# Five vectors as single rows spread by TensorE, and a later transpose of x, in a streaming encoder layer

**Profile.** The page is one execution under the profiler, slowest core; times in us unless marked ns, Lnnn a source line. Parts: engine busy times, 40 slices in busy tenths (PEclk is TensorE's granted clock), DMA queues, the critical chain, the costliest instruction groups (busy, mean ns, idle before and its releaser), DMA issues.

```text
span 3396.5 us, 51397 instructions; the slowest of 8 cores (3385.8 to 3396.5 us)
## 1 busy us (share of the span) xinstructions
PE 3318.9 (98%) x16664; PEld 1574.1 (46%) x16987; DVE 2449.9 (72%) x4112; ACT 1180.8 (35%) x1936; POOL 120.1 (4%) x185
## 2 busy tenths in 40 slices
PE   6999999999999999999999999999999999999998
PEld 3545444444444444444444444444444444444444
DVE  5267678686877868778686877868687786877742
ACT  5431432414333252332415333241433424233231
POOL 1111010000000000000000000000000000000000
PEclk9999999999999999999999999999999999999999
DMA  9789887666474564646456474654647456464543
GB/s 211 160 170 189 271 171 226 204 169 216 161 234 152 167 212 159 232 149 205 174 167 224 146 233 149 192 191 163 211 162 229 154 167 220 152 204 150 189 146 123
DMA packets 189419, 628.50 MB, mean 185 GB/s; under 512 B 65933, under 2 KB 103877, under 8 KB 135015
## 3 DMA queue, kind: packets, MB, share of 16 engines
q1 hardware_dynamic: 68295, 471.97, 39.9%
q0 software_dynamic: 65200, 137.42, 17.4%
q10 hardware_dynamic: 55664, 15.80, 2.6%
HBM read 586.30 MB, written 64.53 MB: 192 GB/s over the span
## 4 chain that ended last, share of the span: by engine, by line
PE 91%; ACT 3%; DMA 3%; issue 1%; DVE 1%; POOL 0%; DVEq 0%; ACTq 0%; POOLq 0%
PE ps L536 57%; PE ps L816 18%; PE ps L765 6%; PE ps L627 3%; PE ps L736 3%; DMA ring<-w_ffn_in 1%; DMA ring<-w_in 1%; ACT ycsb L1024 1%; ACT RR L864 1%; PE ps L594 1%; PE ps L527 1%; PE ps L727 1%; ACT L1024 1%; PE ps L803 1%; PE ps L696 0%
## 5 line engine op out<-in xcount | busy, mean ns | idle before, releaser
L536 PE MATMUL ps<-hT,ring 128*128 128x512 bf16 (+1 forms) x9616 | 2032.1, 370 | 21.2 <-DMA ring<-w_ffn_in 4.2
L536 PEld LDWEIGHTS ps<-hT,ring 128*128 128x128 bf16 x9792 | 934.6, 98 | 1097.9 <-issue 22.8
L1089 DVE SCALAR_TENSOR_TENSOR acc<-gl,wcol,acc 128x512 f32<-128x512 bf16 x1740 | 1187.0, 742 | 0.0
L816 PE MATMUL ps<-ring,RR 128*128 128x512 bf16 x2710 | 597.8, 379 | 3.4
L864 ACT ACTIVATE RR<-ps 128x512 bf16<-128x512 f32 x374 | 209.1, 579 | 823.5 <-PE ps L536 823.3
L816 PEld LDWEIGHTS ps<-ring,RR 128*128 128x128 bf16 x2772 | 271.2, 98 | 326.8 <-issue 0.3
L1357 DVE TENSOR_TENSOR RR<-ps,RR 128x512 bf16<-128x512 f32 x374 | 245.2, 660 | 239.2 <-PE ps L536 239.1
L844 ACT ACTIVATE junk<-xa 128x1024 bf16<-128x1024 f32 x135 | 142.7, 1057 | 757.8 <-DVE xa L1370 561.5
L864 ACT ACTIVATE RR<-ps,vcol 128x512 bf16<-128x512 f32 x340 | 213.3, 670 | 179.5 <-PE ps L536 179.0
L765 PE MATMUL ps<-ring,hT 128*128 128x512 bf16 x977 | 218.5, 379 | 2.2 <-DVE hT L1316 0.5
L1300 DVE TENSOR_TENSOR hT<-ps,RR 128x512 bf16<-128x512 f32 (+1 forms) x136 | 90.1, 667 | 115.5 <-PE ps L727 115.3
(11 more groups left out here) (126 smaller groups left out, 1739.8 us busy)
## 6 DMA issues: line engine op xcount, KB each, us to landing
ring<-wscr SPq DMA_DIRECT2D x396, 1024.0 KB, 4.9
xst<-xp POOLq DMA_DIRECT2D x15, 2048.0 KB, 24.8
yp<-xa POOLq DMA_DIRECT2D x60, 512.0 KB, 6.6
xa<-xp POOLq DMA_DIRECT2D x15, 2048.0 KB, 14.6
wscr<-ring SPq DMA_DIRECT2D x27, 1024.0 KB, 9.5
ring<-wscr SPq DMA_DIRECT2D x30, 768.0 KB, 4.5
ring<-w_ffn_in POOLq DMA_DIRECT2D x40, 512.0 KB, 14.4
ring<-w_in POOLq DMA_DIRECT2D x16, 512.0 KB, 20.4
```

The lines of the kernel that those rows point to most:

```text
L536: ins = pe.matmul(psf(b, width(m)), lhsT=W[:, kc, w0:w0 + 128], rhs=h[:, kc, cols(m)], start=(kc == 0), stop=(kc == 7))
L816: ins = pe.matmul(psf(b), lhsT=RR[:, j, tcol(m, i)], rhs=W[:, kk, :], start=(j == 0), stop=(j == NJ - 1))
L1089: dve.scalar_tensor_tensor(out=ycsb[:, cc, 0:TP] if k == KW - 1 else a, in0=src, scalar=w, in1=a, op0=ALU.mult, op1=ALU.add).then_inc(s_cv ...
```

**Timings so far.**

| | before |
|---|---|
| times of 3 runs, us | 4022.65, 3457.12, 3401.08 |
| the profiled execution, us | 3398.06 (span 3396.5) |
| spans of the eight cores, us | 3385.8 to 3396.5 |
| TensorE matmul busy | 3318.9 us, 98% |
| VectorE busy | 2449.9 us, 72% |
| ScalarE busy | 1180.8 us, 35% |
| chain that ended last | PE 91%, ACT 3%, DMA 3%, issue 1%, DVE 1% |
| granted TensorE clock, mean of a core | 0.996 to 0.997 |

**Task.**

```python
def layer(x, conv_hist, ...):
    h = rmsnorm(x, g_mix)                       # g_mix: 1024 values, along the row
    z = h @ w_in + b_in                         # 1024 x 4096
    a_lin, a_gate, u, v = z[..., :512], z[..., 512:1024], z[..., 1024:1536], z[..., 1536:2048]
    g_a, g_b = sigmoid(z[..., 2048:3072]), sigmoid(z[..., 3072:4096])
    glu = a_lin * sigmoid(a_gate)
    yc = depthwise_causal(concat([conv_hist, glu]), w_dw, b_dw)      # 31 taps, 512 channels
    y_a = silu(layernorm(yc, ln_a_g, ln_a_b)) @ w_a_out + b_a_out
    vn = layernorm(v, ln_v_g, ln_v_b)           # 512 values each
    y_b = (u * spatial_gating(vn, w_s, b_s)) @ w_b_out   # causal 128x128 per group, b_s: 4 x 128
    x = x + (g_a * y_a + g_b * y_b) @ w_o
    gu = rmsnorm(x, g_ffn) @ w_ffn_in
    x = x + (silu(gu[..., :2816]) * gu[..., 2816:]) @ w_ffn_out
    return x, ...                               # rmsnorm(x, g_final) follows
```

**Change tried.** The five vectors are loaded as single rows into partition 0 of `xst`, a buffer that x of the second block fills later. TensorE multiplies each row by a column of ones (six products of 512 columns, in PSUM), and VectorE copies them to the tiles that the spread loads used to fill. The five spread loads are gone. Apart from that, the transposes of x of the second block, and ScalarE's copies of them, go from the middle of the gb projection to a place behind the output projection of the b branch (`bo`).

```diff
+        ROWS = [(g_mix, xst[0:1, 0, :]), (b_in[1536:2048], xst[0:1, 1, 0:512]),
+                (ln_v_g, xst[0:1, 1, 512:1024]), (ln_v_b, xst[0:1, 2, 0:512]),
+                (b_s.rearrange("g t -> (g t)"), xst[0:1, 2, 512:1024])]
+        SPREAD = [(xst[0:1, 0, 0:512], gnb[0][:, 0:512]), (xst[0:1, 0, 512:1024], gnb[0][:, 512:1024]),
+                  (ROWS[1][1], bzb[:]), (ROWS[2][1], gvb[:]), (ROWS[3][1], bvb[:]),
+                  (ROWS[4][1], bsb[:].rearrange("p g t -> p (g t)"))]
...
         # the order of PSUM banks
-        order = [("xT", m, i) for m, i in tiles(0)]
+        order = [("bc", 0, i) for i in range(6)]
+        order += [("xT", m, i) for m, i in tiles(0)]
...
-            order += [("gb", m, i) for i in range(2, 4) for m in M]
+            order += [("gb", m, i) for i in range(2, 8) for m in M]
+            order += [("sa", m, i) for m in M for i in range(4)]
+            order += [("bo", m, c) for c in range(8) for m in M]
             if t == 0:
                 order += [("xT", m, i) for m, i in tiles(1)]
-            order += [("gb", m, i) for i in range(4, 8) for m in M]
-            order += [("sa", m, i) for m in M for i in range(4)]
-            order += [("bo", m, c) for c in range(8) for m in M]
...
         # TensorE
+            pe.wait_ge(d_rows, 16 * len(ROWS))
+            pe.wait_ge(c_mem, 2)
+            for i, (row, _) in enumerate(SPREAD):
+                b = take_bank("bc", 0, i)
+                pe.matmul(psf(b), lhsT=ones_f[0:1, :], rhs=row, start=True, stop=True).then_inc(
+                    pe_["bc"], 1)
...
                 gb_groups(t, 2, 4)
-                if t == 0:
-                    for m, i in tiles(1):
-                        to_hT("xT", m, i)
                 gb_groups(t, 4, 8)
...
                         ins.then_inc(pe_["bo"], 1)
+                if t == 0:
+                    for m, i in tiles(1):
+                        to_hT("xT", m, i)
...
         # ScalarE
-            act.dma_start(out=gnb[0][:], in_=g_mix.partition_broadcast(128)).then_inc(d_gm, 16)
...
-            act.dma_start(out=gvb[:], in_=ln_v_g.partition_broadcast(128)).then_inc(d_cb, 16)
-            act.dma_start(out=bvb[:], in_=ln_v_b.partition_broadcast(128)).then_inc(d_cb, 16)
...
-                gb_sigmoids(t, 2, 4)
-                if t == 0:
-                    for m, i in tiles(1):
-                        from_hT("xT", m, i)
-                gb_sigmoids(t, 4, 8)
+                gb_sigmoids(t, 2, 8)
...
+                if t == 0:
+                    for m, i in tiles(1):
+                        from_hT("xT", m, i)
                 if t + 1 < NIT:
                     gate_sigmoids(t + 1)
...
         # VectorE
-            dve.wait_ge(d_gm, 16)
+            for i, (_, spread) in enumerate(SPREAD):
+                dve.wait_ge(pe_["bc"], i + 1)
+                dve.tensor_copy(out=spread, in_=psf(bank("bc", 0, i))).then_inc(ev_["bc"], 1)
+            dve.wait_ge(ev_["bc"], len(SPREAD))
             for g in x_groups(0):
                 x_normal(g)
...
         # GpSimd: the load that refills xst
                 if t > 1:
                     pool.wait_ge(s_htm[0], tcnt(*tiles(t - 1)[-1]))
+                else:
+                    pool.wait_ge(pe_["bc"], len(SPREAD))
                 pool.dma_start(out=xst[:], in_=rows_of(xs, xp, ITERS[t][0])).then_inc(d_xst, 16)
...
         # SyncE
+            for src, row in ROWS:
+                sp.dma_start(out=row, in_=src.rearrange("(o n) -> o n", o=1)).then_inc(d_rows, 16)
...
-            sp.dma_start(out=bzb[:], in_=b_in[1536:2048].partition_broadcast(128)).then_inc(d_bz, 16)
-            sp.wait_ge(landing(1), ring_landed(1))
-            sp.dma_start(out=bsb[:], in_=b_s.rearrange("g t -> (g t)").partition_broadcast(
-                128)).then_inc(d_bs, 16)
```

More of the change, by code:

```diff
@@ L229, in diag @@
                 d -= n
-        PSUM_STAGES = ("cst", "wdw", "wsm", "rowsum", "wss", "hist", "state", "xT", "gate", "lin",
+        PSUM_STAGES = ("bc", "cst", "wdw", "wsm", "rowsum", "wss", "hist", "state", "xT", "gate", "lin",
                        "u", "v", "yt", "ga", "sgu", "sa", "gb", "ao", "bo", "wo", "hT2", "fg", "fu",
@@ L241, in build_program @@
         d_cch = sem("d_cch")
-        d_bz = sem("d_bz")
-        d_bs = sem("d_bs")
+        d_rows = sem("d_rows")
         d_ws = sem("d_ws")
@@ L250, in build_program @@
         d_xst = sem("d_xst")
-        d_gm = sem("d_g_mix")
         d_xT = sem("d_xT")
@@ L259, in build_program @@
         d_state = sem("d_state")
-        d_cb = sem("d_cb")
         d_gb = sem("d_g_ffn_final")
@@ L618, in v_groups @@
                     if m == S:
-                        pe.wait_ge(d_bz, 16)
+                        pe.wait_ge(ev_["bc"], 3)
                     else:
@@ L931, in v_bias @@
             def v_bias(t):
-                act.wait_ge(d_bz, 16)
+                act.wait_ge(ev_["bc"], 3)
                 for m, i in tiles(t):
@@ L1240, in vector_program @@
                     glu(0, i, [m])
-            dve.wait_ge(d_cb, 16 * 2)
             def spatial_rows():
@@ L1249, in spatial_rows @@
                 dve.wait_ge(pe_["rowsum"], 1)
-                dve.wait_ge(d_bs, 16)
                 b = bank("rowsum", 0, 0)
```

**After the run.** The kernel needs nearly the same time, 0.26% less.

The kernel after the change took 3393.28 us, median of 11 runs, beside 3404.11 us before, median of 11. The ratio of the two is 0.9974, 95% interval 0.9965 to 0.9982: about 8.9 us of 3400 are gone, clear of noise and far within 2%.

A forecast was written before the change was run, and what follows sets the result against it. TensorE, busy for 3318.9 of 3396.5 us, was taken as the bound. Start (3 to 6 us) and transposes (1 to 3) sum to 4 to 9, about 7, off a fastest time of 3401.08: 3394 us, range 3380 to 3455.

The forecast's parts named there:

- TensorE bounds the kernel, and only waits in the first block can be won: Whole kernel: TensorE busy 3318.9 of 3396.5 us; the change acts only in the first block, fifteen others left alone.
- The five spread loads, 1.5 MB, cost 4.6 us of all DMA engines: Start: price estimated from ScalarE's queue, where 2.16 MB took 6.0% of 110 us, 6.6 us of all engines.
- The six copies can run while x is still arriving: Start, VectorE: six copies at 0.69 us each add 4.1 us, but can overlap the arrival of x.
- strongest way to the other side: Rows land late, copies hold x behind the first weights, transposes stand in the merges: costs about 5 us, 3405 us.
- As the weights set both later waits, the v matmuls begin 3 to 6 us sooner: Start: first gate matmul waited 1.92 us and v matmul 8.20 us for weights; 3 to 6 us won should survive.
- 1 to 3 of the 4.0 us of waits around the transposes come back: First block's b projection: TensorE waited 0.29, 1.94 and 1.77 us behind ScalarE; waits for PSUM banks' release remain.
- In their new place the transposes may stand in the chain of merges: Behind the b branch's output projection: part of the adverse case, which costs 5 us or so in all, 3405 us.

**Why the prediction had the sum right and its parts the wrong way round.**

The time was forecast at 3394 us, 4 to 9 us less than before, and 3393.28 was measured. The main cause of the gain is the later transpose of x, not the spread: with the transposes moved alone the mean span of the cores fell by 4.3 us (3392.5 to 3388.2), with the spread by TensorE alone by 1.2 us, with both by 5.6 us. The forecast had it as 1 to 3 us for the move and 3 to 6 us for the spread. That the sum came out is luck: one term was too small, the other too large.

- **TensorE bounds the kernel, and only waits in the first block can be won.** Right. After the first block's last FFN product begins, cores took 3076.6 us before and 3076.0 after; nearly all that changed lies ahead of it.
- **The five spread loads, 1.5 MB, cost 4.6 us of all DMA engines.** The size was too large, the direction right. The price was read from a queue that held five such loads, not four as the prediction says (that changes nothing in it). With three of them gone, 1.05 MB, that queue's share of the first 110 us fell from 6.0% to 4.1%, 2.1 us; by that rate 1.5 MB is an estimated 3 us. The gate's weights landed 1.5 us sooner (26.8 to 25.2) and those of v 3.4 us (51.7 to 48.3). With the five loads left out and nothing in their place the first v matmul came at 49.5 us instead of 52.8, and the mean span fell by 4.7 us.
- **The six copies can run while x is still arriving.** This step failed. They were priced at 0.69 us each, which they take, but each waits for a product on TensorE, a term that the sum left out, and each product took 1.71 us. All six stood ahead of the first scaling of x, which began at 21.3 us on the slowest core, although the first x tile was ready for it at 10.6 and the gain itself was copied by 14.3. The gate then waited for x instead of weights and began at 29.8 us (mean), 2.8 us later than before and 4.5 us after its weights. The prediction had named this as its strongest way to the other side: rows that land late, and copies that hold x behind the first weights. It came true, most of all on cores 1, 3, 5 and 7, where the rows landed 2 to 4 us later than on the others. With the spread alone those four cores took 1.8 us more than before, and the other four 4.2 us less.
- **As the weights set both later waits, the v matmuls begin 3 to 6 us sooner.** They began at 52.9 instead of 52.8. The trace of the slowest core before showed v waiting for weights, and that was read as the only bound. A second chain lay close behind: the gate, ScalarE's sigmoids, its share of the convolution's diagonal matrices, its writing of the bias into the v banks, then v. On four of the eight cores before it already came last, 0.2 to 3.1 us behind v's weights. Once the gate was late, this chain ended last on all eight, and v began 4.5 us after its weights had come. Of what the late gate cost, v regained 2.7 us: from the first gate matmul to the first v matmul it is now 23.1 us instead of 25.8. About 0.9 us of that is v's weights, which no longer hold it; the rest is ScalarE, which begins its diagonals 10.2 us after the gate instead of 12.0, and which had stood 0.85 us in the mean behind its issue of two of the spread loads. When only the gain's two products and copies stood ahead of x, and the other four later, the gate began at 25.3 us, v at 49.2, and the mean span fell by a further 2.3 us. So the saving was there and the order of the copies ate it.
- **1 to 3 of the 4.0 us of waits around the transposes come back.** The mechanism was right and the size too small: the stretch from spatial gating to the second block's gate fell from 50.1 to 46.1 us on the mean. The waits fell from 4.00 to 1.70 us, as forecast. What was missed is the clock: before, after those stops, TensorE had a granted clock of 0.50 (the 1.2 GHz level) for 3 us, and the last 64 matmuls of the b projection took 9.95 us; after, the last 32 took 4.35 us at 1.00, so 64 take 8.70. That is another 1.25 us. The Trainium skill, "TensorE: Matmul & The Clock Gate", Part 1, says that idleness throttles the array to half its clock. The trace agrees as far as it goes: ahead of the 0.50 lie 6.5 us in which TensorE stood for 4.0 us and ran nothing but transposes for 2.5 us. Whether the stops alone would have done it, without transposes between them, no run here tells apart.
- **In their new place the transposes may stand in the chain of merges, the output projections of the two branches.** They cost there what they take: from the first matmul of the b branch's output projection to the second gate 21.7 us instead of 20.0, while the transposes take 1.8 us. That is paid back from the 5.8 us won ahead of it (30.2 to 24.4 us from spatial gating to that projection).

What stays open is the slowest core. It gained 8.9 us where the mean of the cores gained 5.6. The move alone gave it 6.4 us, the spread alone 4.9 us in only two executions, together more than the 8.9 of both. With the change cores 0, 2, 4 and 6 took 3384.6 us in the mean and cores 1, 3, 5 and 7, whose rows land late, 3389.1; one of the latter was the slowest in eight of nine executions. Before, the two groups took 3393.4 and 3391.5 us, and the slowest core was of either group in three of six executions. Why the rows land later on those four cores no run tells, nor why the slowest core gained more than the mean.

**What to carry to other kernels.**

Before a freed transfer is counted as time, follow the consumer's second-latest input too, and on more than the slowest core: here the weights of v came 3.4 us sooner and v did not move, since another chain ended just there. When a load is replaced by work on engines, put ahead of the critical data only what that data needs, and leave the rest to where the engines wait anyway. Stops of TensorE can cost more than their sum, because the clock may fall behind them (here 4.0 us of stops among transposes cost another 1.25 us): look at the granted clock in the stretch after them.

**What the runs showed that was not expected.**

- A product of one row by a column of ones, 128x512 in float32, took 1.71 us at the start of the kernel and 0.95 us (2.84 us for three) when issued right behind the lin projection. The granted clock reads 1.00 in both places, but at the start that reading can't be trusted: the first gate matmuls before, 128x512 in bfloat16, came one each 0.43 us (by their weight loads), also at a reading of 1.00, where later 32 of them took 7.07 us, 0.22 us each. The Trainium skill, "TensorE: Matmul & The Clock Gate", Part 1, says that the array runs at half clock by default until activity releases it; the ratios of 1.8 and 1.9 would fit, and no row here shows the clock itself at the start.
- The five single rows (2 to 4 KB each) were issued by 2.9 us, and the first product that waits for them all began at 6.3 to 6.5 us on cores 0, 2, 4 and 6 and at 8.5 to 10.4 us on cores 1, 3, 5 and 7, beside the large loads of x and weights. The same split shows in both other kernels with rows (6.1 to 6.9 and 8.2 to 10.2 us); its reason is open.
- Dropping SyncE's wait for the lin weights, which stood before a spread load, let the store of the gate's weights go out at 26.6 us instead of 36.2 (slowest cores), amid the loads of lin and v. What that cost v's weights wasn't tried.
